# GpSimd off the activations in the value stage, and a new order of the first recurrent unit and the first query statistics

**Profiler page.** The page is one execution under the profiler, slowest core; times in us unless marked ns, Lnnn a source line. Parts: engine busy times, 40 slices in busy tenths (PEclk is TensorE's granted clock), DMA queues, the critical chain, the costliest instruction groups (busy, mean ns, idle before and its releaser), DMA issues.

```text
span 2084.6 us, 33094 instructions
## 1 busy us (share of the span) xinstructions
PE 2022.1 (97%) x12884; PEld 1955.5 (94%) x12884; DVE 937.1 (45%) x1201; ACT 516.5 (25%) x785; POOL 565.4 (27%) x330
## 2 busy tenths in 40 slices
PE   7899989999989999999989899999999999999999
PEld 7899978999989999999978899999999999999999
DVE  6656666777764333332357454443220333203331
ACT  4366653333334433333311012201100000000000
POOL 3433322222311111111122143233232332323322
PEclk9999999999999999999999999999999999999999
DMA  5211111222233423424277362111111111111112
GB/s 197 96 35 42 43 44 61 93 80 80 88 119 111 147 88 111 147 86 153 96 274 256 121 225 85 41 51 40 50 42 50 50 40 50 41 50 51 40 57 85
DMA packets 71595, 188.43 MB, mean 90 GB/s; under 512 B 9314, under 2 KB 28797, under 8 KB 70781
## 3 DMA queue, kind: packets, MB, share of 16 engines
q1 hardware_dynamic: 41312, 136.97, 19.5%
q10 hardware_dynamic: 30236, 50.82, 6.7%
HBM read 145.09 MB, written 45.81 MB: 92 GB/s over the span
## 4 chain that ended last, share of the span: by engine, by line
PE 89%; DVE 6%; DMA 2%; issue 1%; ACT 1%; POOL 1%; ACTq 0%; DVEq 0%; SPq 0%; POOLq 0%
PE ups L504 65%; PE ups L630 12%; PE ups L656 3%; PE aux L680 3%; PE aux L569 1%; PE aux L593 1%; PE ups L524 1%; PE aux L668 1%; PE ups L668 1%; DMA o_s<-x 1%; DVE x L1345 1%; DVE x L1502 0%; DVE ext L1233 0%; DMA x<-o_s 0%; POOL big L466 0%
## 5 line engine op out<-in xcount | busy, mean ns | idle before, releaser
L504 PE MATMUL ups<-big,wsp 128*128 128x344 f32 x9216 | 1481.9, 322 | 16.5 <-POOL wsp L460 6.5
L504 PEld LDWEIGHTS ups<-big,wsp 128*128 128x128 f32 x9216 | 1462.7, 189 | 32.8 <-issue 14.5
L458 POOL CAST wsp<-wraw 128x1024 fp32r<-128x1024 f32 (+2 forms) x160 | 167.5, 1047 | 1462.9 <-issue 718.0
L460 POOL TENSOR_TENSOR wsp<-wraw,wsp 128x1024 fp32r<-128x1024 f32 (+2 forms) x160 | 382.7, 2392 | 12.8
L630 PE MATMUL ups<-big,wsp 128*128 128x344 f32 x1728 | 304.5, 327 | 0.0
L630 PEld LDWEIGHTS ups<-big,wsp 128*128 128x128 f32 x1728 | 273.1, 190 | 5.4 <-issue 5.2
L1345 DVE RECIPROCAL x<-x 128x1024 f32<-128x1024 f32 x24 | 157.3, 6553 | 76.2 <-ACT x L1018 76.2
L1384 DVE SCALAR_TENSOR_TENSOR x<-ups,ext 128x128 f32<-128x128 f32 (+1 forms) x192 | 58.3, 345 | 209.6 <-PE ups L656 128.7
L1196 ACT ACTIVATE ext<-ext 128x1032 f32<-128x1032 f32 x22 | 23.5, 1068 | 482.5 <-DVE ext L1602 482.4
L1604 DVE TENSOR_TENSOR ext<-ups,ext 128x1032 f32<-128x1032 f32 x22 | 27.1, 1233 | 215.4 <-PE ups L504 215.4
L1618 DVE TENSOR_TENSOR x<-ups,x 128x1032 f32 x24 | 29.6, 1233 | 203.6 <-PE ups L504 203.6
(11 more groups left out here) (196 smaller groups left out, 1190.2 us busy)
## 6 DMA issues: line engine op xcount, KB each, us to landing
wraw<-w_in SPq DMA_DIRECT2D x52, 512.0 KB, 3.5
wraw<-w_ffn_in SPq DMA_DIRECT2D x44, 512.0 KB, 3.2
out_qkv<-x ACTq DMA_DIRECT2D x28, 512.0 KB, 2.7
ext<-out_qkv SPq DMA_DIRECT2D x24, 512.0 KB, 4.3
x<-x_T SPq DMA_DIRECT2D x16, 516.0 KB, 8.3
x<-gate_s SPq DMA_DIRECT2D x16, 516.0 KB, 4.0
wraw<-w_merge SPq DMA_DIRECT2D x16, 512.0 KB, 5.2
wraw<-w_ffn_out SPq DMA_DIRECT2D x16, 512.0 KB, 3.5
```

Of the source, the lines that this page charges most:

```text
L458: nc.gpsimd.tensor_copy(hi, raw).then_inc(w_hi, 1)
L460: nc.gpsimd.tensor_tensor(lo, raw, hi.bitcast(F32), ALU.subtract).then_inc(w_split[slot], 1)
L504: ins = nc.tensor.matmul(ups[:, slot, c, 0:CH], wsp[:, slot, w, k, :], src[:, a, k, c * CH:(c + 1) * CH], start=(k == 0 and w + a == 0), s ...
```

**Timings so far.**

| what | value |
|---|---|
| median of 3 runs | 2087.19 (2086.59 to 2087.64) |
| profiled execution | 2086.37, span 2084.6 |
| PE busy | 2022.1 (97%) |
| DVE, ACT, POOL busy | 937.1, 516.5, 565.4 |
| chain that ended last | PE 89%, DVE 6%, DMA 2% |
| granted clock, mean; 70 to 80; 80 to 90; 310 to 320 | 0.988; 0.57; 0.91; 0.52 |
| PE busy in 60 to 70; 70 to 80; 310 to 320 | 7.19; 6.18; 2.79 of 10 |
| PE waiting, 0 to 400, longest: DVE ext_r L1340; DMA c_one; POOL big L466 | 11.0; 7.7; 3.5 (two waits) |

**Task.**

```python
xn = rmsnorm(x, norm_mix)
lru_x, lru_g, q, k, v = jnp.split(xn @ w_in, SPLITS, axis=-1)
xc = causal_conv(x_ext, w_conv, b_conv)
hs, h_T = rg_lru(xc, pos, h0, w_rg_a, b_rg_a, w_rg_x, b_rg_x, lru_lambda)
y_lru = (hs * jax.nn.gelu(lru_g)) @ w_branch_lru
q = rmsnorm(q.reshape(B, T, N_ATT_HEADS, HEAD_DIM), q_gain)
k = rmsnorm(k.reshape(B, T, N_ATT_HEADS, HEAD_DIM), k_gain)
...
y_att = o @ w_branch_att
x = x + (g_lru * y_lru + g_att * y_att) @ w_o
x = x + (jax.nn.silu(gate) * up) @ w_ffn_out
```

**Patch.**

1. GpSimd keeps only the splitting of weights: VectorE makes all low halves and all sums of squares.
2. The norm weight is loaded first, on SyncE's queue, and a tiny activation loads ScalarE's table before the input is there.
3. The three bias-line matmuls and the copies of their results move from ahead of the first value tile to between tiles.
4. The first lru unit runs tile by tile (each tile through all three column parts), waiting for one low half at a time.
5. The value units get three output buffers; the second value scaling moves behind the normalisation.
6. The first query statistics run after the first column part of the third unit, where they ran before the last part of the second; the second statistics follow one part later.

```diff
             for name, iters, nk, *_ in stream:
                 first = 0
-                def low(k):
-                    pool.wait_ge(nhi_done, k + 1)
-                    nc.gpsimd.tensor_tensor(big1[:, 1, k, :], tmp(k), big1[:, 0, k, :].bitcast(F32), ALU.subtract).then_inc(nlo_pool, 1)
...
-            pe.wait_ge(lines_ld, 48)
-            bias_line(0)
-            bias_line(1).then_inc(u_ps, 1)
-            pe.wait_ge(u_sb, 1)
-            bias_line(2).then_inc(u_ps, 1)
...
+                if n == 2:
+                    pe.wait_ge(lines_ld, 48)
+                    bias_line(0)
+                    bias_line(1).then_inc(u_ps, 1)
+                if n == 4:
+                    pe.wait_ge(u_sb, 1)
+                    bias_line(2).then_inc(u_ps, 1)
...
-            unit("lru", 0, 0, big1, ready=normed_ready)
+            pe.wait_ge(w_split[0], T0["lru"] + 2)
+            pe.wait_ge(ps_free[0], T0["lru"] + 1)
+            for k in range(KT):
+                pe.wait_ge(nlo_done, k + 1)
+                tile("lru", 0, big1, k)
...
-            qk(0, True)
-            with pe.Fori(1, 12) as i:
-                qk(i, False)
+            for c in range(2):
+                unit("qk", 0, 0, big1, parts=(c,))
+                gates(KT - 1, c + 1)
+            unit("qk", 0, 0, big1, parts=(2,))
+            unit("qk", 0, 1, big1)
+            pe.wait_ge(gate_ev, KT * NCH + 1)
+            unit("qk", 1, 0, big1, parts=(0,))
+            stats(0, 0)
+            unit("qk", 1, 0, big1, parts=(1,))
+            stats(1, 0)
+            unit("qk", 1, 0, big1, parts=(2,))
+            unit("qk", 1, 1, big1, parts=(0, 1))
+            stats(0, 1)
+            unit("qk", 1, 1, big1, parts=(2,))
+            with pe.Fori(2, 12) as i:
+                qk(i)
...
-            act.dma_start(gmix[:], A["c_norm_mix"]).then_inc(gmix_ld, 16)
...
+            act.wait_ge(ones_done, 1)
+            nc.scalar.activation(st[:, 0:1], epst[:], ACT.Identity, scale=epst[:])
...
-                if k > 1 and k not in POOL_LOW:
+                if k:
                     dve.wait_ge(nsq_done, k + 1)
-                    step.step(nc.vector.tensor_tensor(sums, sums, x_sq[:, k, :], ALU.add))
-            dve.wait_ge(odd_done, 2)
-            nc.vector.tensor_tensor(sums, sums, odd_sums, ALU.add).then_inc(sum_done, 1)
+                    ins = nc.vector.tensor_tensor(sums, sums, x_sq[:, k, :], ALU.add)
...
             values_scaled(0)
-            values_scaled(1)
             dve.wait_ge(u_stored, 16)
             for k in range(KT):
                 normed(k)
                 if k:
                     normed_low(k - 1)
             normed_low(KT - 1)
+            values_scaled(1)
             values_scaled(2)
...
             values_scaled(3)
             dve.wait_ge(vm_done, 4)
-            wait_low(dve, KT - 1)
```

More of the change, by code:

```diff
@@ L135, in build @@
         x_sq = big1_f32[:, 0]
-        sums, odd_sums, rinv = x_sq[:, 0, :], x_sq[:, 1, :], ext[:, 0, 0:NT]
+        sums, rinv = x_sq[:, 0, :], ext[:, 0, 0:NT]
         fsums, frms = ext[:, 0, 0:NT], ext[:, 3, 0:NT]
-        POOL_LOW = (1, 4, 7)
         lines, relx = (big1_f32[0:NBK + 1, 1, 0:2, :].rearrange("p a n -> p (a n)")[:, c] for c in
@@ L193, in build @@
         ones_done, nsq_done, nadd_done, nst_mm, nrt_done = (sem(n) for n in ("ones_done", "nsq_done", "nadd_done", "nst_mm", "nrt_done"))
-        nf_done, nhi_done, nlo_dve, nlo_pool = sem("nf_done"), sem("nhi_done"), sem("nlo_dve"), sem("nlo_pool")
-        gmix_ld, xhi_done, xlo_done, odd_done, sum_done = (sem(n) for n in ("gmix_ld", "xhi_done", "xlo_done", "odd_done", "sum_done"))
+        nf_done, nhi_done, nlo_done = sem("nf_done"), sem("nhi_done"), sem("nlo_done")
+        gmix_ld, xhi_done, xlo_done, sum_done = (sem(n) for n in ("gmix_ld", "xhi_done", "xlo_done", "sum_done"))
         vm_done = sem("vm_done")
@@ L212, in build @@
         sqc_done = sem("sqc_done")
-        v_stored = two("v_stored")
+        v_stored = [sem(f"v_stored{n}") for n in range(4)]
         bt_fill = sem("bt_fill")
@@ L262, in build @@
         GA, GT = ([tmp(7), ext[:, n, 0:NT]] for n in (1, 3))
-        VO = [ext[:, 2 + j, 0:NT] for j in range(2)]
+        VO = [ext[:, n, 0:NT] for n in (2, 3, 1, 2)]
         s_bank = [ups[:, 1, 0, :], ups[:, 1, 1, :]]
@@ L304, in part @@
             return ap[:, c * CH:(c + 1) * CH]
[L306 to L311, removed]
         def chunks(ap):
@@ L393, in _ @@
                     first = 1
+                    sp.dma_start(gmix[:], A["c_norm_mix"]).then_inc(gmix_ld, 16)
                     weights(0, 0)
@@ L404, in _ @@
                     weights(0, 1)
-                    for j in range(2):
-                        sp.wait_ge(v_stored[j], 16 * 2)
+                    for n in range(4):
+                        sp.wait_ge(v_stored[n], 16)
                     sp.wait_ge(qn_stored[0], 16 * 8)
@@ L513, in bias_line, with tile @@
                 return nc.tensor.matmul(aux[0:HG, g % 2, 0:UL], relx[:, g * HG:(g + 1) * HG], lines[:, g * UL:(g + 1) * UL], start=True, stop=True)
-            pe.wait_ge(lines_ld, 48)
-            bias_line(0)
-            bias_line(1).then_inc(u_ps, 1)
-            pe.wait_ge(u_sb, 1)
-            bias_line(2).then_inc(u_ps, 1)
-            def raw_tile(slot, k):
+            def tile(name, slot, src, k):
                 for c in range(NCH):
                     for w, a in ((0, 0), (0, 1), (1, 0)):
-                        ins = nc.tensor.matmul(ups[:, slot, c, 0:CH], wsp[:, slot, w, k, :], big2[:, a, k, c * CH:(c + 1) * CH],
+                        ins = nc.tensor.matmul(ups[:, slot, c, 0:CH], wsp[:, slot, w, k, :], src[:, a, k, c * CH:(c + 1) * CH],
                                                start=(k == 0 and w + a == 0), stop=(k == KT - 1 and w == 1))
@@ L538, in _ @@
                     pe.wait_ge(xlo_done, n + 1)
-                    raw_tile(0, n)
+                    tile("v", 0, big2, n)
+                if n == 2:
[5 more added lines that the diff above has]
+                    bias_line(2).then_inc(u_ps, 1)
                 if n == 7:
@@ L552, in _ @@
                         pe.wait_ge(ps_free[1], T0["v"] + 1)
-                    raw_tile(1, n - LEAD)
+                    tile("v", 1, big2, n - LEAD)
             unit("v", 1, 0, big2)
@@ L570, in gates @@
                 ins.then_inc(gate_mm, 1)
-            def normed_ready(c, k):
-                if c == 0:
-                    wait_low(pe, k)
-            unit("lru", 0, 0, big1, ready=normed_ready)
+            pe.wait_ge(w_split[0], T0["lru"] + 2)
[3 more added lines that the diff above has]
+                tile("lru", 0, big1, k)
             unit("lru", 0, 1, big1)
@@ L594, in stats, with qk @@
                 ins.then_inc(st_done[j], 1)
-            def qk(i, first):
+            def qk(i):
                 for j in range(2):
[L598 to L608, removed]
+                    unit("qk", i, j, big1, parts=(0, 1))
+                    stats(1 - j, i - 1 + j)
                     unit("qk", i, j, big1, parts=(2,))
@@ L886, in _ @@
                 nc.scalar.activation(x_sq[:, k, :], tmp(k), ACT.Square).then_inc(nsq_done, 1)
-                if k == 2:
+                if k == 7:
                     act.wait_ge(u_sb, 2)
@@ L900, in values_out @@
                 act.wait_ge(unit_done[j], i + (T0["v"] + 2))
-                if i:
-                    act.wait_ge(v_stored[j], 16)
-                nc.scalar.activation(chunks(VO[j]), ups_v[j], ACT.Copy).then_inc(ps_free[j], 1)
+                if n == 3:
+                    act.wait_ge(v_stored[0], 16)
+                nc.scalar.activation(chunks(VO[n]), ups_v[j], ACT.Copy).then_inc(ps_free[j], 1)
             def values_store(n):
-                j = n % 2
                 act.wait_ge(vm_done, n + 1)
-                nc.scalar.activation(sqkv[:, 24 + n, :], VO[j][:, SEQ:NT], ACT.Copy).then_inc(sqc_done, 1)
-                act.dma_start(qkv_s[24 + n], VO[j][:, 0:SEQ]).then_inc(v_stored[j], 16)
+                nc.scalar.activation(sqkv[:, 24 + n, :], VO[n][:, SEQ:NT], ACT.Copy).then_inc(sqc_done, 1)
+                act.dma_start(qkv_s[24 + n], VO[n][:, 0:SEQ]).then_inc(v_stored[n], 16)
             def normed_hi(k):
@@ L917, in _ @@
             values_store(0)
-            values_store(1)
-            for k in range(4):
+            for k in range(3):
                 normed_hi(k)
             values_out(2)
-            for k in range(4, KT):
+            for k in range(3, KT):
                 normed_hi(k)
+            values_store(1)
             values_store(2)
+            values_out(3)
             act.wait_ge(lam_dve, 1)
@@ L929, in _ @@
             nc.scalar.activation(lamt[:, 3, :], lamt[:, 2, :], ACT.Ln).then_inc(lam_act, 1)
-            values_out(3)
             values_store(3)
@@ L1216, in _ @@
             nc.vector.memset(ones[:], 1.0).then_inc(ones_done, 1)
[L1218 to L1221, removed]
             for k in range(KT):
@@ L1225, in _ @@
```

(28 more changed lines are left out.)

**After the run.** About level: a run takes 0.25% more time than it did.

The changed kernel took 2093.23 us (median of 13 runs, 2089.02 to 2098.75) against 2087.05 for the kernel before on the same chip (13 runs, 2085.77 to 2090.26): ratio 1.0025, 95% interval 1.0018 to 1.0033. It is slower by about 5 us; 13.5 faster was forecast. The profiled execution's span is 2089.3, 4.7 over the span of before, and the trace puts all of the 4.7 into the first 350 us: the third query statistics stand 4.78 later than before, the last ones (604.70 for 599.92) still 4.78 later.

A forecast was written before the change was run, and what follows sets the result against it. TensorE was taken as the bottleneck only between waits, with VectorE's tail setting the first gates. 12 gained there plus 2 at the query statistics were to carry to the end: 2073.5 us, between 2066 and 2080.

The forecast's parts named there:

- The 12 us forecast from the head of the kernel: Up to the first gates: VectorE's tail, front and convolution place them near 86, 12 gained of 97.94.
- An early start of TensorE: At the values: table load (1.28) off the path, no bias-line copies ahead; TensorE begins near 10.5, before at 14.82.
- 3.5 us of it kept to the second value pair: Of 4.3 gained at the start about 3.5 remain; the second value pair starts near 38, ends near 61.
- The last low half near 65 us: VectorE's normalising and splitting, 8 x 2.5, with reciprocals 3 earlier: last low half near 65 instead of 75.74.
- The first lru unit without a wait, at full clock: First recurrent unit, tile by tile: TensorE never waits and the clock holds, 61 + 2 x 11.3 = 83.4.
- VectorE's tail then sets the first gates: 13.6 from last low half to VectorE's memset, then front and convolution (about 9 together): first gates near 86.
- The query statistics: 2 gained: TensorE's 10.98 wait at the first statistics is filled, mostly moved to the second ones; 2 remain gained.
- two unit parts would fill the first wait: At the first query statistics: two unit parts (7.5) fill the 10.98 that TensorE has waited.

**Why the prediction was wrong.**

The main cause of the slowdown is the new order of the first query statistics: put alone into the kernel before it gave 2091.92 us against 2086.07 (ratio 1.0022, 1.0013 to 1.0031), and taken alone out of the changed kernel it left 2087.03, the time of before (ratio 1.0001, 0.9993 to 1.0010). The 12 us forecast from the head of the kernel (the first gates, the small matmuls that open the recurrent loop, near 86 instead of 97.94; the second gates follow one unit part later) did not arrive, with the first gates at 96.87, because VectorE had its last low half ready at 74.81 and not near 65, and its block of constants (some twenty small operations on the parameters), which the forecast had counted behind that low half, still stood in front of the first convolution. With that block moved to an earlier idle time of VectorE's, the changed kernel took 2084.83 against 2086.07 (ratio 0.9991, 0.9981 to 1.0000), and with the old query order as well 2077.79 against 2086.61 (ratio 0.9962, 0.9949 to 0.9975). With both repairs the kernel gains about 8 us; as it stands, it loses more than that in these two places. No run shows what moving the constants alone does in the kernel before; in its trace VectorE was done with the first convolution at 94.97, ahead of the first gates at 97.94. The other parts of the change were not undone one by one.

**An early start of TensorE (right), 3.5 us of it kept to the second value pair (wrong).** It started at 10.49, as said, and began the second pair at 42.78, 1.05 later than before. The prediction took 0.8 of the 4.3 off for VectorE's added sums and the bias lines; three terms were missing or too small. One addition of squares on VectorE took 3.43 instead of 1.23 beside GpSimd's weight split, so the third tile came at 17.29 and TensorE stood for 2.43. The clock fell after that wait; these stretches of 2 us of the changed kernel show it (columns: stretch, length, busy us of PE, PEld (TensorE's weight loads), DVE, ACT and POOL with instructions in brackets, granted clock, DMA share, GB/s):

```profile
16.00:18.00 2.00, 0.65 (x2) 0.65 (x3) 2.00 (x2) 2.00 (x3) 0.00 (x0) 0.72 1.14 307
18.00:20.00 2.00, 2.00 (x8) 1.85 (x7) 1.97 (x3) 2.00 (x3) 0.00 (x0) 0.50 0.92 367
20.00:22.00 2.00, 2.00 (x8) 0.66 (x7) 1.12 (x2) 2.00 (x3) 0.00 (x0) 0.93 0.09 35
```

And the bias lines, which before had run ahead of the first tile, now took 1.46 + 0.81 of TensorE's own time between tiles. VectorE's last low half of the raw input was ready at 32.59 in the changed kernel and at 32.62 before: its early start went into the two additions it took over from GpSimd (1.23 each), the bias-line copies that now lie between its tiles (0.94 + 0.55) and waits (0.70 + 0.88 + 0.81).

**The last low half near 65 us (wrong): 74.81.** With 2.5 for each of eight tiles, VectorE was to begin normalising near 45; it began at 47.62. The reciprocals in front of that were forecast 3 earlier and came 1.04 later (38.16 for 37.12), since the first sums had moved from 35.76 to 36.80 with TensorE. VectorE then waited 2.16 for a high half of ScalarE's. And two weight splits of GpSimd (54.45 to 58.94 and 65.77 to 70.15) stretched four of VectorE's operations, 2.07, 3.42, 2.10 and 3.42 for about 1.25 each, by 6.0 together. The estimate counted each at its undisturbed length, although the trace of the kernel before has stretched ones too (3.43 at 58.57).

**The first lru unit without a wait, at full clock (right, but by luck).** It ran its 72 matmuls from 65.44 in 11.44. It did not wait for the late low halves because TensorE was late itself, at 65.44 and not at 61: by an even share of the 11.44 its last tile began near 75.4 (an estimate), 0.6 after the last low half. With the constants moved it began at 64.09 and did wait, 0.22. The prediction also overlooked the PSUM slot of the next unit: it is emptied by an activation that ScalarE reaches only after its last high half and two stores, so TensorE waited 1.87 there; in the kernel before with the tile order alone, 6.41.

**VectorE's tail then sets the first gates (right), near 86 (wrong): 96.87.** The tail was named, and its length, 74.81 to the memset at 86.21, was 11.4. It was hung on a low half at 65 that came at 74.81. From the memset to the gates it was 10.66 and not about 9, since the convolution, beside a weight split of GpSimd's, took 6.54 and not 4.64. The sum was off as well: 65 + 13.6 + 9 is 87.6 and not 86; the 13.6 runs from the start of the last low half on VectorE (71.16 to 84.78) and is 12.4 from its end. (For TensorE, 61 + 2 x 11.3 is 83.6 and not 83.4.) The prediction's mistake of method is here: TensorE's path was worked out with care, VectorE's, which it had itself named as the bound, with undisturbed means. When TensorE reached the gates it waited 6.55, the clock fell, and at the second gates the changed kernel was 1.52 behind before.

**The query statistics: 2 gained (wrong): 3.3 to 4.7 lost** from the second gates to the third statistics, in the traces of the three kernels with the new order (the changed kernel, the kernel before with this order alone, the changed kernel with the constants moved). Two things that the prediction said held: the second statistics came about 12 after the first (322.65 to 334.20 in the changed kernel), behind reciprocal and low half, and TensorE's wait mostly moved to them, 6.68 to 6.69 in all three. What failed is that two unit parts would fill the first wait and leave the first statistics where they were. The last part of the second unit did run ahead of the wait. The first part of the third unit could not: its PSUM slot is emptied by an activation that ScalarE reaches only after the recurrence, at 316.11, so TensorE stood 8.70 for it until 317.28. By then the input of the statistics was 3.30 away (320.58), and the part took 5.54 at the lower clock. So the first statistics, which start the chain of root, reciprocal and low half that the second ones wait for, came 2 to 3 after their input was ready (322.65 for 320.58 in the changed kernel).

And the input itself came about 1.9 later, counted from the second gates: TensorE, done earlier with the second unit, let GpSimd split the next weights just as VectorE closed the recurrence, whose last subtraction went from 1.24 to 3.25. With the statistics put back ahead of the part, that meeting stayed with its 1.87, the stretch from the second gates to the third statistics was 2.16 longer than before, and the kernel took 2090.93 against 2086.61 (ratio 1.0020, 1.0011 to 1.0030). So in the traces about 1.9 goes with the meeting and 1.4 to 2.8, the rest of the 3.3 to 4.7, with the part in front; the times do not tell the two apart. Filling the wait also bought no clock: TensorE stood longer in sum, 8.70 + 6.68 for 2.67 + 10.98, and the clock fell to 0.50 twice (316 to 320 and 332 to 336) where it had fallen once (312 to 320).

The range, 2066 to 2080, and the chance of 0.92 for faster rested on one chain of such steps, each taken at its good end.

**What to carry to other kernels.**

Before work of the bottleneck engine is brought forward, follow the other engines' program order to the next point where it must wait for them: a block that was hidden behind a slow unit (here 8 us of small constants on VectorE) can become the path as soon as that unit is fast, and here moving it took about 7 us off. Where a wait belongs to a chain on other engines, the operation that starts that chain comes first; work put in front of it to fill the wait can delay the chain (here by 2 to 3 us in the traces), and it fills nothing if its own slot is emptied only when that wait is nearly over. And ask what each earlier finish releases: here it sent GpSimd's weight split into the last operations that everybody was waiting for.

**What the runs showed of the hardware.**

Operations of VectorE's with two SBUF inputs that met a weight split of GpSimd's did not run beside it: they ended about one undisturbed length after it. In the changed kernel the subtraction with two SBUF inputs that started at 311.35 ended at 314.60, 1.08 after GpSimd's (310.85 + 2.67 = 313.52), nearly its own undisturbed length of 1.24; operations of VectorE's end 1.09 to 1.10 behind the splits that end at 14.87, 58.94 and 70.15. The Trainium skill, page "SBUF — State Buffer", section "SBUF: two separate sides", states that GpSimd and VectorE hold a shared pair of ports like a lock for a whole instruction, VectorE with two SBUF inputs among the cases; the trace agrees with that number. Small work can pay the same: a 128x8 operation with one SBUF tensor as input, 0.17 elsewhere in that block, took 2.29 at 78.34, ending at 80.63 where GpSimd's operation (78.21 + 2.39) ended at 80.60. Not every operation is held up: in the kernel before, a reciprocal on VectorE took its usual 6.55 (320.47 to 327.02) although GpSimd's split began in the middle of it, at 323.89.

TensorE's clock fell to 1.2 GHz (0.50) in the changed kernel at 18 to 20 us after a wait of just 2.43 that followed its first 18 matmuls; the kernel before, with its bias lines ahead, shows 1.00 in all 2-us stretches from 8 to 24.
